# A cap of six on the gathered rows in flight in an expert stage

## The chip, the cores and the metric

The kernel runs on one core of a Trainium2 chip. The metric is the device time of one launch in microseconds (us); the runs of a kernel are compared by their median. Engines are named as the profile names them: PE is TensorE, PEld its weight loads, DVE is VectorE, ACT is ScalarE, POOL is GpSimd, SP is SyncE, which issues the plain DMAs.

## The reference

One inference step of a two-layer backbone over 128 context tokens and 512 latent tokens of width 1024. Each layer mixes tokens in four branches and then runs an expert retrieval (PEER). Only the retrieval matters here. For a token, eight heads choose 16 of 16384 experts each, so 128 picks; `h` is the token's modulated row:

```python
qh = (xb @ wq).reshape(t, PEER_HEADS, 2, half)
s = jnp.einsum('thpd,hpnd->thpn', qh, keys)
sv, si = lax.top_k(s, PEER_TOPK)
...
best, pos = lax.top_k(cand, PEER_TOPK)
e = jnp.take_along_axis(cidx, pos, -1)
g = jax.nn.softmax(best, -1)
act = jax.nn.gelu(jnp.einsum('thkd,td->thk', u_tab[e], xb))
return jnp.einsum('thk,thkd->td', (g * act), v_tab[e])
```

So each token reads 128 rows of `u_tab` for a dot product each, and 128 rows of `v_tab` for a weighted sum. A LayerNorm of the residual follows.

## The kernel before, in words

The program is a chain of stages with a barrier between them, in a loop over the two layers: modulation, projection, attention, scans, merge, the query projection, a routing stage for the first token tile, and then five expert stages, one for each tile of 128 tokens (tile 0 is the context, tiles 1 to 4 are latent). `build` writes three copies of the expert stage: the first tile, the loop body for tiles 1 to 3, and the last tile.

An expert stage (`expert_stage`, from L566) holds one token per partition. A gather is one indirect DMA on GpSimd's queue (L605): for pick `n` it brings 128 rows of 1024 float32 values, one row for each partition, 512 KB in all. Gathers 0 to 127 read the u table, 128 to 255 the v table. They go into a ring of 16 buffers (`SLOTS`, L563); buffer `n % 16` has a semaphore `s_rows[n % 16]` of its own, which is raised by 16 when a gather has landed and is never reset between tiles, so the value that is waited for is worked out from the tile's number (`turn`, in a register).

GpSimd's order: it waits for the tile's indices (`s_idx`), then issues gather after gather. Before gather `n`, from 16 on, it waits until DVE has used row `n - 16` (`s_used`, L613). In the first tile of a layer it issues gathers 0 to 15 itself at the start. In every tile but the last it ends with the first 16 gathers of the next tile (L616 to L619), with indices that the routing has made meanwhile (`route.s.idx`, L616) and the same wait for a used row (L618); so the later tiles begin with 16 rows in place. The stage ends with a drain (L583), the clearing of the stage's semaphores by GpSimd (L78) and a barrier (L79).

DVE's order: it waits for the stage's loads (x, shift, scale, gate, gamma, beta and the weights g, all through `s_in`), works out `h` (L641, L642), and then takes the rows in order. For each u row it waits for the arrival (L645) and does one multiply-and-sum (L654). Then come a few small operations for the activation, and for each v row one multiply-add into one of two sums (L672, L675). From row 20 on, before every sixth row, DVE does one portion of the routing of the next tile (`Route.vector`, L469 and on: top-16 searches at L476 to L480, wide operations at L508 to L513). The last tile has no routing. At the end come the sum, the residual and the norm (L553 to L560, L681 to L683).

SP issues the stage's loads at its start, eight of the expert stage and five of the routing (through `Loads`, L103), and later the stores. PE and ACT have a few operations of the routing.

Of the kernel before, what the change touches and what calls it, by code (L numbers as in the profile page):

```python
# [32 lines left out]
PICKS = HEADS * TOPK  # L33
# [527 lines left out]


SLOTS = 16  # L563


def expert_stage(nc, e, l, i, row, s_rows, first, last):  # L566
# [3 lines left out]
    route_next = not last  # L570
    per_tile = 2 * PICKS // SLOTS
    turn = l * TILES + i
    with Stage(nc, "expert") as st:
# [5 lines left out]
        stats, mv = st.sb("stats", [P, 2, 6]), st.sb("mv", [P, 5])  # L579
        s_idx, s_in, s_used, s_dve, s_cub, s_tanh, s_var, s_std, s_x, s_out = (  # L580
            st.sem(n) for n in ("idx", "in", "used", "dve", "cub", "tanh", "var", "std", "x", "out"))
        route = Route(st, e, l, i + 1) if route_next else None
        with nc.Block() as block:  # L583
            @block.sync
            def _(sp):
                sp.dma_start(idx[:], rows(e.EIDX, i * P)).then_inc(s_idx, 16)
                ld = Loads(sp, s_in)
                ld(x[:], rows(e.X, i * P))
                for buf, part in ((shift, 3), (scale, 4), (gate, 5)):
                    ld(buf[:], e.MOD[i, part * D:(part + 1) * D].partition_broadcast(P))  # L590
                ld(gamma[:], e.ln2_g[l].partition_broadcast(P))
                ld(beta[:], e.ln2_b[l].partition_broadcast(P))
                ld(g[:], rows(e.G, i * P))
                if route_next:
                    route.load(sp)
                    route.store(sp)
                sp.wait_ge(s_x, 1)
                sp.dma_start(rows(e.X, i * P), sums[:, 0, :]).then_inc(s_out, 16)
                sp.wait_ge(s_out, 16)

            @block.gpsimd
            def _(pool):
                def gather(n, idx):
                    k = n % PICKS
                    pool.indirect_dma_start(  # L605
                        out=row[:, n % SLOTS, :], out_offset=None, in_=e.peer_u if n < PICKS else e.peer_v,
                        in_offset=bass.IndirectOffsetOnAxis(ap=idx[:, k:k + 1], axis=0),
                    ).then_inc(s_rows[n % SLOTS], 16)

                pool.wait_ge(s_idx, 16)  # L610
                for n in range(0 if first else SLOTS, 2 * PICKS):
                    if n >= SLOTS:
                        pool.wait_ge(s_used, n - SLOTS + 1)  # L613
                    gather(n, idx)
                if route_next:
                    pool.wait_ge(route.s.idx, 1)  # L616
                    for n in range(SLOTS):
                        pool.wait_ge(s_used, 2 * PICKS - SLOTS + n + 1)  # L618
                        gather(n, route.idx)  # L619

# [1776 lines left out]
def build(nc, e):  # L2397

    with ExitStack() as ctx:
        s_rows = [ctx.enter_context(nc.semaphore(f"rows{n}")) for n in range(SLOTS)]  # L2400
        start_stage(nc, e)
        with nc.Fori(0, DEPTH) as l:
            mod_stage(nc, e, l)
            project_stage(nc, e, l, 0, e.w_in[l], IN_W, e.PR[ROW_LAT:ROW_LAT + LAT, :], e.PR[ROW_CTX:ROW_CTX + CTX, :])
            attention_stage(nc, e, l)
            scan_pass(nc, e, l)
            rwkv_pass(nc, e, l)
            merge_stage(nc, e, l)
            project_stage(nc, e, l, 3, e.peer_wq[l], 2 * HEADS * HALF, e.QH[CTX:, :], e.QH[0:CTX, :])
            route_stage(nc, e, l, 0)  # L2410
            with Stage(nc, "experts") as st:
                row = st.sb("row", [P, SLOTS, D])
                expert_stage(nc, e, l, 0, row, s_rows, first=True, last=False)
                with nc.Fori(1, TILES - 1) as i:
                    expert_stage(nc, e, l, i, row, s_rows, first=False, last=False)
                expert_stage(nc, e, l, TILES - 1, row, s_rows, first=False, last=True)
        end_stage(nc, e)
# [53 lines left out]
```

## Time and profile before

| what | us |
|---|---|
| runs shown: median (lowest to highest, 3 runs) | 10878.56 (10846.09 to 10887.49) |
| the profiled execution's own time | 10818.12 |
| its span, first to last instruction | 10816.3 |
| DVE busy | 6603.6 (61% of the span) |
| PE busy | 4858.8 (45%) |
| POOL busy | 4387.3 (41%) |
| gathers of the v rows (L605), GpSimd busy | 1341.6, 1280 of them |
| multiply-and-sum of the u rows (L654), DVE busy | 1520.3, 1280 of them |
| multiply-add of the v rows (L675), DVE busy | 1566.2, 1260 of them |
| DVE waiting for u rows (L654) | 79.4 |

The page divides the span into 40 slices of 270 us and shows each engine's busy share in tenths. The view by stretch gives each engine's busy time and number of instructions in a piece of the span, then PE's granted clock, the mean busy share of the 16 DMA engines and what they moved in GB/s. The view of a line gives the count, the least, median and greatest duration in ns, the first and last start, and for DMAs the time from issue to landing. The view of waits gives the total, the count and the longest of each. The view in order of time gives start, duration and, in brackets, the idle time before and what ended it. A name with a q (POOLq) is an engine's sequencer, whose instructions do not count as busy.

### The profile page before, as it was taken

The numbers are of one execution on the slowest core, as the hardware profiler recorded it, in microseconds if no ns is written. First come the engines' busy times: TensorE is split into PE (matmuls) and PEld (weight loads), VectorE is DVE, ScalarE is ACT, GpSimd is POOL, SyncE is SP. The second block draws the span as 40 slices with busy tenths as digits, with TensorE's granted clock in tenths as the row PEclk, the third lists the DMA queues.
The fourth block names the chain that finished last, engine by engine and source line by source line (L and its number), as shares of the span: only waits on it lengthen the run. The fifth ranks groups of instructions, "written<-read, shape, count | busy, mean of one in ns | idle before, by whom it ended". The sixth has DMA issues, their size and how long they took to land. (4 is left out here: it accounts for less than half of the span.)

```text
span 10816.3 us, 76763 instructions
## 1 busy us (share of the span) xinstructions
PE 4858.8 (45%) x26538; PEld 3927.8 (36%) x26538; DVE 6603.6 (61%) x8819; ACT 1270.2 (12%) x1946; POOL 4387.3 (41%) x2958
## 2 busy tenths in 40 slices
PE   6998286388771000000069982854887710000000
PEld 2886286278441000000038862853784410000000
DVE  3332565622246989989933326756223479999889
ACT  0002233212100000000000022422121000000000
POOL 1330322322014776776713303223220147767766
PEclk8996598578886555555589955986778855555555
DMA  4331311300325989989943312113003259989889
GB/s 162 115 123 38 112 36 59 137 30 28 136 82 202 363 322 327 353 322 336 381 155 124 116 34 111 52 61 120 30 28 145 77 217 354 334 325 360 322 323 376
DMA packets 625924, 1981.55 MB, mean 183 GB/s; under 512 B 73173, under 2 KB 97109, under 8 KB 618713
## 3 DMA queue, kind: packets, MB, share of 16 engines
q0 software_dynamic: 368640, 1342.34, 33.5%
q1 hardware_dynamic: 256906, 634.53, 16.1%
q8 instruction: 194, 3.18, 0.1%
q14 instruction: 184, 1.51, 0.0%
HBM read 1831.58 MB, written 151.36 MB: 183 GB/s over the span
## 5 line engine op out<-in xcount | busy, mean ns | idle before, releaser
L605 POOL DMA_INDIRECT experts_row<-in_peer_u,expert_idx x1152 | 1490.1, 1294 | 857.8 <-issue 347.8
L654 DVE CUSTOM_DVE_ANT_0 expert_junk<-experts_row,expert_h 128x1024 f32<-128x1024 f32 x1280 | 1520.3, 1225 | 104.0 <-DMA experts_row<-in_peer_u,expert_idx 79.4
L675 DVE SCALAR_TENSOR_TENSOR expert_sums<-experts_row,expert_wt,expert_sums 128x1024 f32<-128x1024 f32 x1260 | 1566.2, 1302 | 8.1 <-DMA experts_row<-in_peer_v,expert_idx 3.1
L605 POOL DMA_INDIRECT experts_row<-in_peer_v,expert_idx x1280 | 1341.6, 1048 | 440.7 <-issue 377.8
L334 POOL TENSOR_TENSOR proj_wl<-proj_w,proj_wh 128x4096 fp32r<-128x4096 f32 (+1 forms) x56 | 499.8, 8925 | 2221.9 <-DVE proj_wh L382 2221.9
L444 PE MATMUL expert_pt<-expert_ident,expert_q 128*128 128x128 f32 x128 | 28.8, 418 | 2638.2 <-DMA expert_iota<-in_iota 2638.2
L444 PEld LDWEIGHTS expert_pt<-expert_ident,expert_q 128*128 128x128 f32 x128 | 26.2, 225 | 2639.7 <-DMA expert_iota<-in_iota 2639.7
L311 PE MATMUL proj_ps<-proj_wl,proj_hT 128*128 128x512 f32 (+1 forms) x2240 | 881.8, 394 | 97.3 <-POOL proj_wl L334 97.3
L311 PE MATMUL proj_ps<-proj_wh,proj_hT 128*128 128x512 f32 (+1 forms) x2240 | 881.2, 393 | 0.0
L311 PE MATMUL proj_ps<-proj_wh,proj_hTl 128*128 128x512 f32 (+1 forms) x2240 | 880.8, 393 | 0.0
L187 PE MATMUL mod_ps<-mod_w,mod_c_in 128*2 128x512 f32 x384 | 175.9, 618 | 809.6 <-DMA mod_w<-in_w_mod 809.6
L324 DVE COPY proj_o<-proj_ps 128x512 f32<-128x512 f32 (+1 forms) x112 | 76.8, 685 | 747.3 <-PE proj_ps L311 747.3
L1691 POOL TENSOR_TENSOR scan_kl<-scan_hkT,scan_ex 128x1024 f32<-128x1024 f32 x70 | 178.7, 2553 | 826.4 <-ACT scan_ex L1656 826.4
L311 PEld LDWEIGHTS proj_ps<-proj_wl,proj_hT 128*128 128x128 f32 x2240 | 424.3, 189 | 194.6 <-issue 98.8
L311 PEld LDWEIGHTS proj_ps<-proj_wh,proj_hT 128*128 128x128 f32 x2240 | 424.3, 189 | 95.9
L311 PEld LDWEIGHTS proj_ps<-proj_wh,proj_hTl 128*128 128x128 f32 x2240 | 424.1, 189 | 96.1
L378 DVE SCALAR_TENSOR_TENSOR proj_dist<-proj_w 128x2048 f32<-128x2048 f32 (+1 forms) x112 | 288.3, 2574 | 240.4 <-PE proj_ps L311 237.9
L2229 POOL TENSOR_TENSOR rw_lev<-rw_nm,rres_levels 128x1024 f32<-128x1024 f32 x140 | 356.6, 2564 | 188.4 <-PE rw_ps L2143 167.1
L187 PEld LDWEIGHTS mod_ps<-mod_w,mod_c_in 128*2 128x2 f32 x384 | 32.3, 87 | 951.5 <-issue 923.7
L2263 DVE TENSOR_TENSOR rw_invT<-rw_invT,rw_ps 128x512 f32<-128x512 f32 x120 | 82.6, 688 | 483.4 <-PE rw_ps L2152 483.4
L2219 POOL TENSOR_TENSOR rw_kd<-rw_x,rw_dec 128x1024 f32<-128x1024 f32 x10 | 23.7, 2367 | 781.6 <-ACT rw_emid L2192 781.6
L324 ACT COPY proj_o<-proj_ps 128x512 f32<-128x512 f32 (+1 forms) x168 | 97.9, 582 | 1954.7 <-PE proj_ps L311 1954.7
(485 smaller groups left out, 11256.9 us busy)
## 6 DMA issues: line engine op xcount, KB each, us to landing
proj_w<-in_w_in SPq DMA_DIRECT2D x46, 2048.0 KB, 9.8
mod_w<-in_w_mod SPq DMA_DIRECT2D x24, 2048.0 KB, 7.7
scratch_PR<-proj_o SPq DMA_DIRECT2D x46, 1024.0 KB, 5.3
rprep_xs<-scratch_PR SPq DMA_DIRECT2D x30, 928.0 KB, 12.8
gprep_xs<-scratch_PR SPq DMA_DIRECT2D x30, 768.0 KB, 7.8
scratch_RQ<-rprep_res SPq DMA_DIRECT2D x10, 2304.0 KB, 7.3
merge_gates<-scratch_PR SPq DMA_DIRECT2D x10, 2048.0 KB, 7.4
experts_row<-in_peer_v,expert_idx POOLq DMA_INDIRECT x1280, 6.5
```

The source lines that it names most:

```text
L187: mm = pe.matmul(ps[0:2, j % 2, :], c_in[:, k, :], w[:, j % 2, k, :], start=(k == 0), stop=(k == KD - 1))
L311: mm = pe.matmul(ps[:, m, 0:width], ours[:, k, m * P:(m + 1) * P], theirs[:, b, k, 0:width], start=(k == 0 and n_product == 0), stop=(k == ...
L324: copy(o[:, b, m, 0:width], ps[:, m, 0:width]).then_inc(s, 1)
L334: pool.tensor_tensor(w_low[:, b, :, cols], w[:, b, :, cols], w_high[:, b, :, cols], ALU.subtract).then_inc(s_low, 1)
L378: dve.scalar_tensor_tensor(out=dist[:, :, cols], in0=w[:, b, blocks, cols], scalar=4097.0, in1=w[:, b, blocks, cols], op0=ALU.mult, op1=AL ...
L444: t = pe.transpose(self.pt[:, b // 4, (b % 4) * P:(b % 4 + 1) * P], self.q[:, b, :], self.ident[:])
L605: pool.indirect_dma_start(out=row[:, n % SLOTS, :], out_offset=None, in_=e.peer_u if n < PICKS else e.peer_v, in_offset=bass.IndirectOffse ...
L654: dve.tensor_tensor_reduce(junk[:, n % 2], row[:, n % SLOTS, :], h[:], 1.0, 0.0, ALU.mult, ALU.add, hid[:, n:n + 1]).then_inc(s_used, 1)
L675: ins = dve.scalar_tensor_tensor(out=acc, in0=row[:, n % SLOTS, :], scalar=wt[:, k:k + 1], in1=acc, op0=ALU.mult, op1=ALU.add)
L1691: pool.tensor_tensor(kl[:, v % 2], hkT[:], ex[:, v % 2], ALU.mult).then_inc(h.kl, 1)
L2229: pool.tensor_tensor(of_dir(lev[:, v % 2], d), of_dir(nm, d), over8(r.levels[:, v, d, :]), ALU.mult).then_inc(sd[d].lev, 1)
L2263: dve.tensor_tensor(part, part, change, ALU.add).then_inc(sd[d].xt, 1)
```

## The change

Before gather `n` GpSimd waits until gather `n - 6` has landed. The wait is tied to an instruction of its own that raises a new semaphore `landed` by one; nobody waits for that semaphore. It stands before all gathers of a stage from number 6 on in the first tile and from 16 on in the later ones, and before the 16 gathers for the next tile. Gathers 0 to 15 of a first tile also repeat the wait for the indices, which were waited for already. The number of buffers, the wait for a used row and the order of the gathers stay.

```diff
 SLOTS = 16
+IN_FLIGHT = 6
...
+        s_landed = st.sem("landed")
...
+                def landed(n):
+                    pool.wait_ge(s_rows[n % SLOTS], turn * (16 * per_tile) + 16 * (n // SLOTS + 1))
+                    pool.sem_inc(s_landed, 1)
+
                 pool.wait_ge(s_idx, 16)
                 for n in range(0 if first else SLOTS, 2 * PICKS):
+                    if n >= IN_FLIGHT:
+                        landed(n - IN_FLIGHT)
                     if n >= SLOTS:
                         pool.wait_ge(s_used, n - SLOTS + 1)
+                    else:
+                        pool.wait_ge(s_idx, 16)
                     gather(n, idx)
                 if route_next:
                     pool.wait_ge(route.s.idx, 1)
                     for n in range(SLOTS):
+                        landed(2 * PICKS + n - IN_FLIGHT)
                         pool.wait_ge(s_used, 2 * PICKS - SLOTS + n + 1)
                         gather(n, route.idx)
```

## Rows read from the trace of the kernel before

**Rows 1.** The page: the span, and DVE's busy tenths in 40 slices.

```profile
span 10816.3 us, 76763 instructions
...
DVE  3332565622246989989933326756223479999889
```

**Rows 2.** Busy time by stretch, layer 0: first loads, then half tiles.

```profile
core 0: us, PE busy (x) PEld busy (x) DVE busy (x) ACT busy (x) POOL busy (x), PEclk, DMA share, GB/s
3379.50:3394.00 14.50, 0.00 (x0) 0.00 (x0) 0.07 (x1) 0.00 (x0) 11.14 (x12) 0.50 1.01 374
...
3396.60:3585.10 188.50, 7.16 (x48) 6.97 (x48) 180.02 (x392) 4.69 (x8) 153.13 (x117) 0.52 0.95 349
...
3809.80:4002.20 192.40, 8.46 (x48) 8.28 (x48) 180.17 (x392) 5.97 (x9) 155.30 (x116) 0.52 0.89 310
4006.80:4196.00 189.20, 0.00 (x0) 0.00 (x0) 187.33 (x197) 1.59 (x2) 140.88 (x137) 0.50 0.99 374
...
5229.00:5392.50 163.50, 0.00 (x0) 0.00 (x0) 161.70 (x129) 0.89 (x1) 119.84 (x122) 0.50 1.01 398
```

**Rows 3.** DVE's longest waits in the expert stage of layer 0: us, times, longest.

```profile
DVE expert_h L641 <- DMA expert_g<-scratch_G: 94.2, 5, 20.8
DVE expert_junk L654 <- DMA experts_row<-in_peer_u,expert_idx: 36.0, 68, 1.4
```

**Rows 4.** DVE's waits for rows: tiles 0, 1 of layer 0; tile 0 of layer 1.

```profile
DVE expert_junk L654 <- DMA experts_row<-in_peer_u,expert_idx: 4.2, 9, 0.9
...
DVE expert_junk L654 <- DMA experts_row<-in_peer_u,expert_idx: 8.3, 14, 1.1
...
DVE expert_junk L654 <- DMA experts_row<-in_peer_u,expert_idx: 6.3, 13, 0.9
```

**Rows 5.** Gathers (L605): 3407:3422, 3815:3900, 5229:5380 and 5013:5034 us.

```profile
L605 POOL DMA_INDIRECT experts_row<-in_peer_u,expert_idx x12: 937/972/1974, 3406.0 to 3421.0; - x12
...
DMA to landing us min/median/max: 14.2/14.3/15.2
...
L605 POOL DMA_INDIRECT experts_row<-in_peer_u,expert_idx x51: 933/1362/1995, 3813.3 to 3899.5; - x51
...
DMA to landing us min/median/max: 5.3/6.1/6.8
...
L605 POOL DMA_INDIRECT experts_row<-in_peer_v,expert_idx x118: 933/974/1915, 5228.4 to 5379.6; - x118
...
DMA to landing us min/median/max: 5.8/6.5/7.5
...
L605 POOL DMA_INDIRECT experts_row<-in_peer_u,expert_ridx x16: 933/937/940, 5014.1 to 5032.7; - x16
...
DMA to landing us min/median/max: 7.7/8.0/8.3
```

**Rows 6.** Order of time, DVE, first tile: two of its row operations.

```profile
3408.43 1.23 DVE L654 CUSTOM_DVE_ANT_0 expert_junk<-experts_row,expert_h 128x1024 f32<-128x1024 f32 x1
...
3419.95 1.23 DVE L654 CUSTOM_DVE_ANT_0 expert_junk<-experts_row,expert_h 128x1024 f32<-128x1024 f32 x1
```

**Rows 7.** Order of time, first tile: gathers beside DVE running back to back.

```profile
3434.11 1.22 DVE L654 CUSTOM_DVE_ANT_0 expert_junk<-experts_row,expert_h 128x1024 f32<-128x1024 f32 x1
...
3434.16 1.99 POOL L605 DMA_INDIRECT experts_row<-in_peer_u,expert_idx  x1 [0.30 <-issue]
...
3435.26 1.22 DVE L654 CUSTOM_DVE_ANT_0 expert_junk<-experts_row,expert_h 128x1024 f32<-128x1024 f32 x1
...
3436.45 1.99 POOL L605 DMA_INDIRECT experts_row<-in_peer_u,expert_idx  x1 [0.30 <-issue]
```

**Rows 8.** GpSimd's sequencer: L618, L78 at one tile's end; one gather after L618.

```profile
L618 POOLq EVENT_SEMAPHORE  x8: 17/17/17, 3760.2 to 10402.8; - x8
...
L78 POOLq EVENT_SEMAPHORE_RANGE_CLEAR  x21: 38/38/38, 3791.4 to 3792.7; - x21
...
3761.44 0.94 POOL L605 DMA_INDIRECT experts_row<-in_peer_u,expert_ridx  x1 [0.30 <-issue]
```

## The prediction

> **What bounds the kernel now.** I read the page first, then busy time by stretch, then the waits, then single gathers. The span is 10816.3 us, and DVE is at eight tenths or more from slice 14 to 20 and again from 34 to 40 [rows 1]: these are the two expert stages, one per layer, and only they are touched. Each holds five token tiles, and a tile has two halves of 128 gathered rows, which I call the u half (dot products, L654) and the v half (weighted sums, L675).
>
> By halves [rows 2]: the v half of the second tile is DVE's, busy 187.33 of 189.20 us. In the u halves DVE is busy 180 of 188.5 us (first tile) and 180 of 192.4 us (second); a large part of the rest is waiting for rows. In the v half of the last tile, which has no routing work beside it, the DMA share is 1.01 at 398 GB/s: the transfers set the pace. Over the first layer DVE waits 94.2 us for the loads at the five tile starts but only 36.0 us for gathered rows, in 68 waits [rows 3]. By tile these row waits are 4.2 us in the first tile of layer 0, 8.3 us in its second and 6.3 us in the first tile of layer 1 [rows 4]. So whatever the change does to gathers, it can win back or lose little while the rows keep coming; the question is whether they do.
>
> **How many are in flight.** Gathers in flight are the time to landing divided by the time between two issues [rows 5].
> - First tile, 3407 to 3422 us: 14.3 us to landing. Rows land 1.28 us apart, read off DVE, which there takes each row as it lands: 3408.43 to 3419.95 is nine rows, 11.52 / 9 [rows 6]. That is 14.3 / 1.28 = 11.2 in flight. The cap of six binds.
> - Second tile, u half: 6.1 us to landing, 50 issues from 3813.3 to 3899.5, or 1.72 us each: 3.5 in flight. It does not bind.
> - Last tile, v half: 6.5 us, 117 issues in 151.2 us, or 1.29 us: 5.0 in flight. It does not bind, by about one issue.
> - The 16 gathers made for the next tile: 8.0 us, 15 issues in 18.6 us, or 1.24 us: 6.5 in flight. It binds by about half an issue, under 1 us a gather, and these rows are not read until after the tile change, whose loads alone cost DVE 94.2 / 5 = 18.8 us [rows 3]. Cost nothing; if that cover were gone, at most 8.3 - 6 x 1.28 = 0.6 us once a tile.
>
> **The change, part by part.**
>
> *The extra instruction.* Before a gather GpSimd now runs one wait-and-increment. 2548 of the 2560 gathers have it (all but the first six of each layer). The nearest row is the semaphore wait on L618, which already stands before one gather in each of eight tiles: it takes 17 ns, starts at 3760.2 while the gather before it still runs, and the gather behind it starts at 3761.44 after the usual 0.30 us [rows 8]. So GpSimd's sequencer does it beside the running gather: zero. The far end is its full price in a row of sequencer instructions, 21 clears from 3791.4 to 3792.7, 1.3 / 20 = 0.065 us [rows 8]. I take zero because that row is the same instruction in the same place; the far end is a rival below. The register sum for the wait's target is needed once per 16 gathers and goes the same way. A new semaphore adds one clear per tile: 10 x 0.065 = 0.65 us.
>
> *The wait, where it does not bind.* Behind it stand the gather and its wait for a free slot; DVE waits for the row. Where the sixth-last row landed before the previous gather began, no issue moves. That is so in the u halves of all but the first tile of a layer and in the last tile: zero.
>
> *The wait, where it binds: the first tile of each layer.* Here 16 gathers go out while the stage's own loads (shift, scale, gate, queries, keys) use the same DMA engines, whose share is 1.01 from 3379.5 to 3394 [rows 2]. The queue grows to 11.2 and is worked off only later, since GpSimd is slower than the transfers once DVE runs back to back: a gather that starts just after a DVE operation (3434.11 and 3434.16) takes 1.99 us, ending after the next DVE start at 3435.26, and the next one starts at 3436.45, so 2.29 us per gather against 1.28 us per landing [rows 6, 7]. The deep queue is a store of rows that covers this stretch. Capping it at six throws away 11.2 - 6 = 5.2 rows of lead, 5.2 x 1.28 = 6.7 us. It does not slow the landings themselves: six queued rows are 6 x 1.28 = 7.7 us of transfer, above the 6.1 us that a gather took with 3.5 in flight [rows 5].
>
> What is late next is DVE at the end of that u half, which has no slack (it already waits 4.2 and 6.3 us there). The loss is at most the whole lead, 6.7 us. At least it is what the second tile shows, which never has such a lead: 192.4 - 188.5 = 3.9 us [rows 2]. I take 5 us, near the middle, because a starved DVE gives GpSimd some of it back: in the stretch of rows 6 the median gather takes 0.97 us, not 1.99 [rows 5]. Two layers: 10 us. The v half behind it is DVE's own and passes the delay on.
>
> A rule bears on what a held gather costs. The row shows that GpSimd next to a DVE that is busy 99% of a v half with two-input operations takes 140.88 / 137 = 1.03 us per gather [rows 2], so it is mostly not blocked. The Trainium skill's "SBUF — State Buffer", section "Who interferes with whom", says that the second of the two to issue fully blocks until the first is done. By that rule each gather released in the middle of a DVE operation would take up to 1.99 instead of 0.94 us; for the twelve or so held gathers per layer that is 12.6 us, 25 us in all, on top of the 10, and the forecast would be 10914 us. The u half bears the rule out, the v half does not; I keep the rows' 10 us.
>
> Sum: 0 + 0.65 + 10 = about 11 us on the profiled execution's 10818.1 us (span 10816.3). That execution is 60 us below the median of the three runs, 10878.56 (10846.09 to 10887.49). Put on the median: 10878.6 + 11 = **10889 us**, +0.1%. About 0.5%, 54 us, is what a measurement of this kernel can tell from no change.
>
> **Rivals.**
> 1. *The extra instruction is not hidden* (slower). Its place is GpSimd between two gathers; the price is up to 0.065 us. It tells where GpSimd sets the pace: some 116 gathers in each of eight u halves beside routing (7.5 us each, 60 us), and the two last tiles, where the cycle of 0.94 + 0.30 + 0.065 = 1.305 us would pass the landing's 1.28: 0.025 x 240 x 2 = 12 us. With the 11 above 83 us: 10962 us. It decides from (54 - 11) / (8 x 116 + 480) = 0.03 us exposed per gather. For it: nothing in this trace shows an increment between gathers, only a wait. Against it: eight times out of eight the wait is free. 0.15.
> 2. *Shorter queues help* (faster). The loads of a first tile stand in the same DMA engines as up to eleven gathers, and DVE waits 20.8 us for them against (94.2 - 20.8) / 4 = 18.4 us at the other starts [rows 3]: 2.4 us per layer. If gathers released by landings also fell into step with DVE and every row wait vanished, 36.0 x 2 = 72 us more: 10878.6 - 77 = 10802 us. Against it: in the first 6 x 1.24 = 7.4 us, before six are out, nothing changes, and six rows still stand before the loads; in the other u halves the wait is idle, so no start moves. 0.07. "DMA: Bandwidth & Descriptors" of the Trainium skill, section "SWDGE vs HWDGE vs iDMA", says that each DMA engine takes turns between the queues that feed it; by that a shorter gather queue frees nothing for the loads while it is not empty, and the gain would be 0. No row here separates that from service in order of arrival.
> 3. *It hardly acts.* The lead of the first tile is rebuilt elsewhere or the cap is only reached for the prefetch: 10879 us, within noise of my forecast. For it: in eight tiles of ten the cap is idle. Against it: 11.2 in flight twice. 0.16.
>
> **How the numbers follow.** My forecast has 0.62, the rivals 0.15, 0.07 and 0.16. Forecast and third rival are both within 0.5%; of the first rival a small part stays under 54 us and of the second as well, so same 0.80, slower 0.14, faster 0.06. The range: down to 10845, no cost and the lowest run seen; up to 10965, which takes in the first rival at its full price and, below it, the blocked gathers of the rule. What is left out is most of the second rival and anything worse than the first.
>
> **What would show it.** In the changed profile: in the first tile's stretch from 3407 us on, time to landing near 6 to 8 us instead of 14.3 and gathers that wait for a landing; its u half longer by 4 to 7 us with more DVE waits on rows; the u half of the second tile still 192 us and the last v half still 163.5; the gap before a gather still 0.30 us where nothing binds. Wrong: a gap of 0.36 us or more everywhere (rival 1), a u half of the second tile below 188 us or a tile start clearly under 18 us (rival 2), or more than 6 in flight in the first tile.

## The result, and the profile after

| | before | after |
|---|---|---|
| median of 20 runs each, us | 10863.38 | 10886.1 |
| lowest to highest, us | 10837.11 to 10890.34 | 10846.81 to 10916.4 |
| the profiled execution's own time, us | 10818.12 | 10846.81 |
| ratio of the times, 95% interval | 1 | 1.0024 [1.0013, 1.0036] |

The changed kernel is slower by 0.24%, some 26 us: within the 0.5% of the forecast, but more than nothing, and more than twice the 11 us of its sum. The profiled execution of the kernel before lies 19 us under the lowest of its twenty runs, and that of the changed kernel is the lowest of its own, so the two traces can be set side by side. Their spans differ by 28.7 us. In the changed kernel's lines the gather is L607, its new wait-and-increment L614, the u row operation L665 and the v row operation L686.

The page of the changed kernel, as [rows 1]: the span and DVE's busy tenths.

```profile
span 10845.0 us, 79483 instructions
...
DVE  3332575622247989989933326656223479999888
```

The same two expert stages fill slices 14 to 20 and 34 to 40, and the last slice has gone from 9 to 8. Busy time by stretch, layer 0, as [rows 2]: u half of the first tile, u half and v half of the second, v half of the last.

```profile
core 0: us, PE busy (x) PEld busy (x) DVE busy (x) ACT busy (x) POOL busy (x), PEclk, DMA share, GB/s
3395.00:3590.80 195.80, 7.91 (x48) 7.72 (x48) 181.47 (x392) 4.68 (x8) 155.53 (x123) 0.52 0.94 339
3815.40:4009.80 194.40, 7.35 (x48) 7.16 (x48) 180.73 (x392) 5.97 (x9) 157.85 (x116) 0.52 0.88 307
4015.50:4203.30 187.80, 0.00 (x0) 0.00 (x0) 186.09 (x193) 1.59 (x2) 140.75 (x134) 0.50 0.98 372
5234.10:5409.70 175.60, 0.00 (x0) 0.00 (x0) 162.05 (x129) 0.58 (x1) 129.20 (x124) 0.50 0.98 375
```

Two stretches have grown, each with DVE's work unchanged. The first tile's u half went from 188.5 to 195.8 us. The last tile's v half went from 163.5 to 175.6 us, and it moved 375 GB/s instead of 398. The second tile's halves are within 2 us of before.

To add this up I take from the records of DVE's row operations, for each of the ten tiles, the u half (start of its first row operation to start of its last), the v half (start of the first to end of the last), and the tile's start (the stretch before the first row operation, in which DVE waits for the loads):

| us, both layers together | before | after | difference |
|---|---|---|---|
| first tiles, u halves | 379.0 | 389.9 | +10.9 |
| six tiles between, u halves | 1154.0 | 1150.7 | -3.3 |
| last tiles, u halves | 338.6 | 342.8 | +4.2 |
| last tiles, v halves | 326.4 | 344.8 | +18.4 |
| all other v halves | 1504.2 | 1502.2 | -2.0 |
| ten tile starts | 168.9 | 162.0 | -6.9 |
| both expert stages | 4041.6 | 4063.7 | +22.1 |

So 22.1 of the 28.7 us lie in the expert stages: about 11 more in the first tiles' u halves and 23 more in the last tiles, less some 11 in the rest (0.8 more between the halves and at the tile ends included). The other 6.6 us lie outside the two expert stages, in code that the change does not touch.

DVE's waits in layer 0, as [rows 3], with the v rows beside them:

```profile
DVE expert_h L652 <- DMA expert_g<-scratch_G: 92.5, 5, 19.4
DVE expert_junk L665 <- DMA experts_row<-in_peer_u,expert_idx: 41.4, 87, 1.5
DVE expert_sums L686 <- DMA experts_row<-in_peer_v,expert_idx: 12.9, 27, 1.2
```

The waits for loads are about as before. The waits for v rows are new: over the whole span the page has 19.7 us of them before L686, where the kernel before had 3.1 us before the same operation. By tile, as [rows 4] (first tile of layer 0, its second, first tile of layer 1):

```profile
L665 DVE CUSTOM_DVE_ANT_0 expert_junk<-experts_row,expert_h x128: 1214/1224/1294, 3394.9 to 3590.7; 128x1024 f32<-128x1024 f32 x128
...
  DMA experts_row<-in_peer_u,expert_idx: 9.7, 21
...
  DMA experts_row<-in_peer_u,expert_idx: 9.5, 19
...
  DMA experts_row<-in_peer_u,expert_idx: 8.4, 15
```

The first tile waits 9.7 us instead of 4.2. The gathers, as [rows 5]: first tile, last tile's v half, and the 16 for the next tile.

```profile
L607 POOL DMA_INDIRECT experts_row<-in_peer_u,expert_idx x12: 962/976/987, 3406.0 to 3420.1; - x12
...
DMA to landing us min/median/max: 6.6/6.6/7.0
...
L607 POOL DMA_INDIRECT experts_row<-in_peer_v,expert_idx x124: 933/974/1818, 5233.2 to 5401.9; - x124
...
DMA to landing us min/median/max: 4.6/6.5/6.7
...
L607 POOL DMA_INDIRECT experts_row<-in_peer_u,expert_ridx x16: 933/937/940, 5020.4 to 5039.0; - x16
...
DMA to landing us min/median/max: 6.2/6.5/6.7
```

In the first tile a gather now lands after 6.6 us instead of 14.3; at 14.1 / 11 = 1.28 us from start to start that is 5.2 in flight where there were 11.2. The 16 for the next tile land after 6.5 us instead of 8.0 and take the same 18.6 us.

Last, what the wait does. In order of time, GpSimd: the first gathers held in the first tile, then two places of the last tiles (layer 0 and layer 1).

```profile
3384.93 0.94 POOL L607 DMA_INDIRECT experts_row<-in_peer_u,expert_idx  x1 [0.31 <-issue]
3388.26 0.94 POOL L607 DMA_INDIRECT experts_row<-in_peer_u,expert_idx  x1 [2.39 <-DMA experts_row<-in_peer_u,expert_idx]
3390.82 0.94 POOL L607 DMA_INDIRECT experts_row<-in_peer_u,expert_idx  x1 [1.62 <-DMA experts_row<-in_peer_u,expert_idx]
...
5225.56 0.96 POOL L607 DMA_INDIRECT experts_row<-in_peer_v,expert_idx  x1 [0.30 <-issue]
5228.93 1.44 POOL L607 DMA_INDIRECT experts_row<-in_peer_v,expert_idx  x1 [2.42 <-DVE expert_hid L665]
...
10771.00 0.98 POOL L607 DMA_INDIRECT experts_row<-in_peer_v,expert_idx  x1 [0.30 <-issue]
10774.32 1.17 POOL L607 DMA_INDIRECT experts_row<-in_peer_v,expert_idx  x1 [2.34 <-DMA experts_row<-in_peer_v,expert_idx]
```

The first three are the cap at work: gather 6 starts only after gather 0 has landed. The other four were not forecast. They are gathers 128 and 129 of the first layer's last tile and 226 and 227 of the second's, and before 129 and 227 GpSimd idles 2.42 and 2.34 us. The releasers named are only the last events before; the row whose buffer gather 129 takes, 113, had been used some ten rows earlier. The landing that it waits for is that of row 123, which DVE took at 5225.77, 0.03 us after it:

```profile
5225.77 1.23 DVE L665 CUSTOM_DVE_ANT_0 expert_junk<-experts_row,expert_h 128x1024 f32<-128x1024 f32 x1
```

So gather 129 starts 5228.93 - 5225.77 + 0.03 = 3.19 us after the landing that it waits for. A held gather usually starts 0.80 us after it (the least value in nine of the ten tiles, by the landing records). The same 3.19 us stands at 129 and 227 in both last tiles. After such a pause the flow is thinner for a while; the view of L607 for the two stretches that follow the first pause:

```profile
L607 POOL DMA_INDIRECT experts_row<-in_peer_v,expert_idx x40: 937/967/1818, 5240.2 to 5296.0; - x40
...
DMA to landing us min/median/max: 5.3/6.3/6.6
...
L607 POOL DMA_INDIRECT experts_row<-in_peer_v,expert_idx x47: 936/974/993, 5300.0 to 5358.8; - x47
...
DMA to landing us min/median/max: 6.4/6.5/6.5
```

From 5240 to 5296 a gather starts every 55.8 / 39 = 1.43 us with 6.3 / 1.43 = 4.4 in flight; from 5300 on every 58.8 / 46 = 1.28 us with 5.1. The 39 slow ones cost 0.15 us each, 6 us, on top of the 2.1 us of the pause.

What is slower there is the gather itself. GpSimd's busy time in the two stretches, and in each one gather beside a row operation of DVE:

```profile
core 0: us, POOL busy (x), PEclk, DMA share, GB/s
5240.20:5297.00 56.80, 44.87 (x40) 0.50 0.98 365
5300.00:5359.80 59.80, 45.71 (x47) 0.50 1.03 410
...
5248.06 1.28 DVE L686 SCALAR_TENSOR_TENSOR expert_sums<-experts_row,expert_wt,expert_sums 128x1024 f32<-128x1024 f32 x1 [0.61 <-DMA experts_row<-in_peer_v,expert_idx]
5248.56 1.59 POOL L607 DMA_INDIRECT experts_row<-in_peer_v,expert_idx  x1 [0.30 <-issue]
...
5320.35 0.97 POOL L607 DMA_INDIRECT experts_row<-in_peer_v,expert_idx  x1 [0.30 <-issue]
5320.51 1.28 DVE L686 SCALAR_TENSOR_TENSOR expert_sums<-experts_row,expert_wt,expert_sums 128x1024 f32<-128x1024 f32 x1
```

In the slow stretch GpSimd is busy 44.87 / 40 = 1.12 us per gather, in the other 45.71 / 47 = 0.97 us. In both it idles only the usual 0.30 us before each, so in the slow stretch the pace is that of GpSimd's longer gathers, and not of the transfers. The gather at 5248.56 starts 0.50 us into an operation of DVE that ends at 5249.34, and ends 0.81 us after it, at 5250.15. The gather at 5320.35 starts 0.16 us before the operation then running ends (DVE goes straight on to the next at 5320.51), and also ends 0.81 us after it. By the records this holds for every gather over 1.05 us in the last tiles, from the second that the stage issues, of all fourteen traces of this case, 1933 of them: each began inside a DVE operation and ended 0.80 to 0.85 us after it. Of the 12.3 us that the last v half of layer 0 has grown by, 4.2 us are GpSimd's waits and 8.1 us longer gathers; in layer 1 it is 2.9 and 3.0 us of 6.0.

### The profile page after: what moved, and what is told of

Read it like the earlier page. It is cut to its first block and busy times, and to the rows that moved or that the text cites. A ratio compares the mean times of both kernels' runs of the same rounds, so it can differ in the third digit from the quotient of the medians.

```text
span 10845.0 us, 79483 instructions
## 1 busy us (share of the span) xinstructions
PE 4864.0 (45%) x26538; PEld 3935.4 (36%) x26538; DVE 6600.9 (61%) x8819; ACT 1269.3 (12%) x1946; POOL 4403.6 (41%) x2958
## 5 line engine op out<-in xcount | busy, mean ns | idle before, releaser
L607 POOL DMA_INDIRECT experts_row<-in_peer_u,expert_idx x1152 | 1483.9, 1288 | 855.9 <-issue 307.9
L665 DVE CUSTOM_DVE_ANT_0 expert_junk<-experts_row,expert_h 128x1024 f32<-128x1024 f32 x1280 | 1522.6, 1225 | 113.5 <-DMA experts_row<-in_peer_u,expert_idx 88.9
L686 DVE SCALAR_TENSOR_TENSOR expert_sums<-experts_row,expert_wt,expert_sums 128x1024 f32<-128x1024 f32 x1260 | 1564.9, 1299 | 25.6 <-DMA experts_row<-in_peer_v,expert_idx 19.7
L607 POOL DMA_INDIRECT experts_row<-in_peer_v,expert_idx x1280 | 1360.4, 1063 | 446.8 <-issue 310.9
```

What stands on the lines that cost most here:

```text
L607: pool.indirect_dma_start(out=row[:, n % SLOTS, :], out_offset=None, in_=e.peer_u if n < PICKS else e.peer_v, in_offset=bass.IndirectOffse ...
L665: dve.tensor_tensor_reduce(junk[:, n % 2], row[:, n % SLOTS, :], h[:], 1.0, 0.0, ALU.mult, ALU.add, hid[:, n:n + 1]).then_inc(s_used, 1)
L686: ins = dve.scalar_tensor_tensor(out=acc, in0=row[:, n % SLOTS, :], scalar=wt[:, k:k + 1], in1=acc, op0=ALU.mult, op1=ALU.add)
```

## The experiments

Twelve kernels ran, four at a time on one chip, each four with their own runs of the kernel before. The first four ask whether the added instructions or the cap make the loss, and in which tiles; the next four size the cap in the last tiles; the last four ask about the pauses and about the lead of the first tile. The ratio is against the kernel before of the same four, from twelve runs of each kernel except the cap of 4 (five) and the one marked; the halves are read as above from one trace each, layer 0 first.

| kernel | median us | ratio [95%] | u half, first tiles | v half, last tiles |
|---|---|---|---|---|
| cap of 16 | 10860.28 | 0.9996 [0.9981, 1.0012] | 190.0, 190.2 | 182.6, 164.0 |
| cap in the first tiles only | 10851.78 | 0.9992 [0.9975, 1.0009] | 195.7, 193.4 | 163.2, 163.2 |
| cap in all but the last tiles | 10861.38 | 1.0004 [0.9989, 1.0019] | 194.6, 193.6 | 172.7, 162.3 |
| cap of 16, waits doubled | 10856.09 | 0.9988 [0.9973, 1.0003] | 190.8, 188.4 | 163.3, 163.3 |
| the changed kernel again | 10878.69 | 1.0021 [1.0007, 1.0036] | 194.5, 193.5 | 174.5, 171.8 |
| cap of 6, last tiles only | 10878.56 | 1.0020 [1.0007, 1.0034] | 190.1, 191.2 | 182.9, 187.5 |
| cap of 4, last tiles only | 11011.05 | 1.0148 [1.0130, 1.0166] | 187.8, 193.0 | 217.4, 218.9 |
| cap of 8 everywhere | 10857.62 | 1.0012 [0.9998, 1.0026] | 191.6, 191.2 | 163.2, 163.4 |
| last tiles, not at the two places | 10849.97 | 0.9997 [0.9980, 1.0013] | 190.1, 189.7 | 182.8, 163.3 |
| cap of 7, last tiles only | 10873.48 | 1.0010 [0.9995, 1.0025] | 190.2, 191.0 | 175.7, 171.6 |
| last tiles only, waits doubled | 10873.83 (one run) | | 190.4, 191.7 | 182.6, 177.6 |
| cap only on gathers 6 to 15 | 10870.11 | 1.0013 [0.9995, 1.0031] | 193.7, 192.9 | 182.8, 168.6 |

**A cap of 16.** All the instructions of the change, but a wait that the ring of 16 implies anyway.

```diff
-IN_FLIGHT = 6
+IN_FLIGHT = 16
```

> Keeps the added instruction before every gather from number 16 on, but has it wait for the landing of the sixteenth-last row, which must have been used anyway: the instruction without the cap. Theory A (the loss has two parts: in the first tile of a layer the cap takes away the lead of rows; in the last tile GpSimd's sequencer, with twice the instructions, pauses at gathers 129 and 227 and loses rows that nothing gives back): the first tiles' u halves are as before, 188 to 191 us; the pauses of about 2.3 us at gathers 129 and 227 of the last tiles stay, their v halves take 168 to 176 us; about 15 to 20 us over the kernel before, ratio 1.0015 to 1.002. Theory B (in the last tile it is the cap itself that bites): no pauses, v halves of 163.5 us, ratio 1.000. Theory C (each added instruction costs GpSimd up to 0.065 us): the gap before every gather grows from 0.30 to 0.36 us, u halves of all tiles longer, ratio 1.005 or more.

The time is that of the kernel before. So the loss is made by the size of the cap, and not by the some 2500 instructions. The trace also warns: the v half of its last tile of layer 0 took 182.6 us without any pause at 129 or 227, and DVE waited for v rows there (the row is for the whole span):

```profile
DVE expert_sums L686 <- DMA experts_row<-in_peer_v,expert_idx: 21.6, 43, 1.0
```

A last tile can thus run in the thinner flow without a pause. One trace of a last tile proves little; the medians have to decide.

**The cap in the first tiles only.**

```diff
-                    if n >= IN_FLIGHT:
+                    if first and n >= IN_FLIGHT:
...
-                        landed(2 * PICKS + n - IN_FLIGHT)
+                        if first:
+                            landed(2 * PICKS + n - IN_FLIGHT)
```

> The cap of six with its instruction in the first tile of each layer alone, and before the 16 gathers that this tile makes for the next. Theory A: the first tiles' u halves take 194 to 196 us as in the changed kernel, DVE begins them about 2 us sooner after the stage's start than before, the last tiles' v halves take 163.5 us as before; about 8 us over the kernel before, ratio 1.0005 to 1.001. Theory B: the same first tiles, the same last tiles. Theory C: 2 of 10 tiles with the instruction, ratio 1.001.

The u halves are as long as in the changed kernel. The time shows nothing: the 8 to 10 us that the trace has are 0.0008 to 0.0009, at the upper end of the interval.

**The cap in all but the last tiles.**

```diff
-                    if n >= IN_FLIGHT:
+                    if not last and n >= IN_FLIGHT:
```

> The changed kernel without the added instruction and the cap in the last tile of each layer. Theory A and theory B: the last tiles go back to 163.5 us in the v half and 165 to 174 us in the u half, which gives back some 20 us of the change's 24; ratio to before 1.0005 to 1.001. It tells the last tile's share. Theory C: ratio 1.003 to 1.004, since eight of ten tiles still have it. If the last tile is not the place of the loss, the ratio stays at 1.0024.

1.0004: most of the loss went with the last tiles' cap, though the interval still reaches 1.0019. The trace misses the expectation in one tile: without any cap there the last v halves took 172.7 and 162.3 us.

**A cap of 16 with two waits before each gather.**

```diff
-IN_FLIGHT = 6
+IN_FLIGHT = 16
...
                         landed(n - IN_FLIGHT)
+                        landed(n - IN_FLIGHT)
...
                         landed(2 * PICKS + n - IN_FLIGHT)
+                        landed(2 * PICKS + n - IN_FLIGHT)
```

> As the first of these (wait for the sixteenth-last row), with the added instruction twice: three instructions of GpSimd's sequencer per gather instead of two. Theory A: pauses come after a fixed number of instructions, so the distance of 98 gathers between pauses becomes about 65: gathers near 91, 157 and 222 of the last tile; three pauses in place of two, u and v half of the last tiles each longer by 5 to 12 us; ratio 1.002 to 1.004. If the pauses hang on the gathers and not on the instructions, they stay at 129 and 227. Theory B: ratio 1.000. Theory C: twice the exposed price, ratio 1.01.

Some 5000 added instructions cost nothing, and no pause moved or came. What remained was that the cap of six itself costs time in the last tiles. That became theory D, with chance as its rival.

**The changed kernel again** (no edit).

> The changed kernel once more, beside the three variants below on the same chip. If the cap of six costs what the first measurement said, 1.001 to 1.0035 of the kernel before (10 to 38 us more). Of that the first tiles hold about 11 us (u halves 195 and 194 us instead of 188.5 and 190.5). In the trace: pauses of GpSimd's sequencer of over 1 us at gathers 129 and 227 of both last tiles. If the first measurement was a matter of the chip it ran on, 1.000.

The loss is there again, on another chip than that of the first four, and so are the pauses at 129 and 227 in both last tiles (2.42, 2.36, 2.33 and 2.34 us).

**The cap of six in the last tiles only.**

```diff
-                    if n >= IN_FLIGHT:
+                    if last and n >= IN_FLIGHT:
...
-                        landed(2 * PICKS + n - IN_FLIGHT)
```

> The cap of six stands only in the last tile of each layer. Theory D (the rest of the loss, some 15 us, is made by the cap in the two last tiles): ratio 1.0008 to 1.002, first tiles as before (188 to 191 us, 14 us to landing), last v halves 167 to 177 us each instead of 163.3, GpSimd's pauses at gathers 129 and 227. Rival E (the last tiles' times differ from run to run whatever the cap, between four and five gathers in flight): ratio 0.999 to 1.0005, v halves anywhere between 163 and 183 us, and no pattern.

1.0020: two tiles of ten, 480 of the 2548 waits, carry about the whole loss. The v halves came out longer than expected (182.9 and 187.5), and the profiled run is the slowest of its twelve. The u half of layer 0's last tile took 195.0 us there, before any pause. The pause at 129 in layer 1, in order of time:

```profile
10727.76 0.97 POOL L607 DMA_INDIRECT experts_row<-in_peer_v,expert_idx  x1 [0.30 <-issue]
10731.15 1.43 POOL L607 DMA_INDIRECT experts_row<-in_peer_v,expert_idx  x1 [2.42 <-DVE expert_hid L664]
```

**A cap of four in the last tiles only.** The edit of the last experiment, and:

```diff
-IN_FLIGHT = 6
+IN_FLIGHT = 4
```

> A cap of four, only in the last tiles: the dose. Where four are in flight every gather waits for the fourth-last landing; with a time to landing near 5 us and 0.8 us from landing to the released gather's start, (5 + 0.8) / 4 = 1.45 us a row instead of 1.28: 0.17 x 250 = 42 us per last tile, 85 us in all, ratio near 1.007 (1.004 to 1.010) under theory D. Under rival E, in which four are in flight part of the time anyway, at most 1.003.

157 us, nearly twice what was expected, and far beyond what chance in four or five in flight could give. The size was off because a gather is slower when it is held. L607, v half of the last tile of layer 1:

```profile
L607 POOL DMA_INDIRECT experts_row<-in_peer_v,expert_idx x120: 933/1287/1960, 10736.3 to 10939.7; - x120
...
  DMA experts_row<-in_peer_v,expert_idx: 26.9, 26
...
DMA to landing us min/median/max: 4.4/5.7/6.7
```

The median gather takes 1.29 us on GpSimd instead of 0.97, a row comes every 203.4 / 119 = 1.71 us, and the landing takes 5.7 us instead of the 5 that I put in. The longer gather follows from the row operations: a held gather starts 0.80 us after a landing, when DVE is some 0.78 us into its 1.28 us operation on that row, and ends 0.81 us after that operation, which makes 1.28 - 0.78 + 0.81 = 1.31 us. The pauses at 129 and 227 again end 3.19 us after the landing that is waited for, here the fourth-last.

**A cap of eight everywhere.**

```diff
-IN_FLIGHT = 6
+IN_FLIGHT = 8
```

> A cap of eight everywhere: in the first tiles 11.2 - 8 = 3.2 rows of lead are lost instead of 5.2, so their u halves come to about 192 us (half of the loss); in the last tiles, where five are in flight, the cap has three gathers of room. Theory D: last v halves 163 to 165 us, no pauses at 129 and 227, ratio 0.9985 to 1.0008. If the cap costs through the extra instruction at each gather, whatever its size, ratio near 1.002 as with six.

The first tile of layer 0 is in between, as expected (191.6 us; 9.2 us to landing, 17.0 / 13 = 1.31 us from start to start, 7.0 in flight); that of layer 1, 191.2 us, cannot be told from no cap. The last tiles are clean: gather 227 of layer 1 starts after the usual gap.

```profile
L607 POOL DMA_INDIRECT experts_row<-in_peer_u,expert_idx x14: 968/976/1195, 3427.8 to 3444.8; - x14
...
DMA to landing us min/median/max: 9.1/9.2/9.5
...
10781.78 0.97 POOL L607 DMA_INDIRECT experts_row<-in_peer_v,expert_idx  x1 [0.31 <-issue]
10783.06 0.97 POOL L607 DMA_INDIRECT experts_row<-in_peer_v,expert_idx  x1 [0.30 <-issue]
```

The median of 1.0012 lies above the expected end, 1.0008, and its interval takes in both no loss and that of six; the time of this run settles nothing.

**The cap of six in the last tiles, but not at the two places.**

```diff
 IN_FLIGHT = 6
+SKIP = (*range(126, 135), *range(224, 233))
...
-                    if n >= IN_FLIGHT:
+                    if last and n >= IN_FLIGHT and n not in SKIP:
...
-                        landed(2 * PICKS + n - IN_FLIGHT)
```

> The cap of six only in the last tiles, but not before gathers 126 to 134 and 224 to 232. Theory P (the loss comes from the two pauses, in which the gather starts 3.19 us after the landing that it waits for instead of 0.80, and from the slow stretch that follows each): no pauses over 1 us, last v halves 163 to 166 us, ratio 0.9990 to 1.0010, about 15 us below the kernel with the cap at every gather of the last tile. Theory R (a cap of six leaves too little room everywhere in a last tile, the pauses are only where it is seen): v halves still 170 to 187 us and ratio still 1.0012 to 1.003.

Of some 240 waits per last tile 18 are gone, and by the medians the loss with them: 0.9997, where the cap at every gather gave 1.0020 in the four before (the intervals overlap between 1.0007 and 1.0013). Gather 227 of layer 1, in order of time (the gather is L608 here):

```profile
10782.15 0.98 POOL L608 DMA_INDIRECT experts_row<-in_peer_v,expert_idx  x1 [0.30 <-issue]
10783.43 0.97 POOL L608 DMA_INDIRECT experts_row<-in_peer_v,expert_idx  x1 [0.31 <-issue]
```

The v half of layer 1 is back at 163.3 us. That of layer 0 was 182.8 us, a miss of the expectation: no pause, but the thinner flow from within the u half on, as in the run with a cap of 16.

**A cap of seven in the last tiles only.** As with the cap of four, but:

```diff
-IN_FLIGHT = 6
+IN_FLIGHT = 7
```

> A cap of seven, only in the last tiles. The landing that is waited for comes one row, 1.28 us, earlier. Theory P: at gathers 129 and 227 the start is still 3.19 us after that landing, which is 3.19 - 1.28 = 1.91 us after the sixth-last one instead of the usual 1.09 to 1.15, so the gap grows by 0.8 us instead of 2.0 to 2.1; ratio between that of a cap of six (1.002) and none: 0.9995 to 1.0015. With a cap of eight the same sum gives 0.63 us, below 1.09, and there was no pause.

The gaps are 1.13 and 1.07 us in layer 0, 1.14 and 1.07 in layer 1: 0.8 us above the usual 0.30, as worked out, and again 3.19 us after the landing waited for. Gather 227 of layer 1:

```profile
10785.77 0.97 POOL L607 DMA_INDIRECT experts_row<-in_peer_v,expert_idx  x1 [0.30 <-issue]
10787.82 1.78 POOL L607 DMA_INDIRECT experts_row<-in_peer_v,expert_idx  x1 [1.07 <-DVE expert_sums L685]
```

The ratio, 1.0010, stands between none and six, but its interval holds both.

**The cap of six in the last tiles with two waits before each gather.**

```diff
-                    if n >= IN_FLIGHT:
+                    if last and n >= IN_FLIGHT:
+                        landed(n - IN_FLIGHT)
...
-                        landed(2 * PICKS + n - IN_FLIGHT)
```

> The cap of six only in the last tiles, with two wait-and-increment instructions before each gather instead of one. If the pauses sit at a place in the instruction stream, they move to about half the count from the stage's start (near gathers 70 and 120, and more of them); if they sit at the gather's own count, they stay at 129 and 227. If an instruction costs time when the cap is close to binding, the start after a landing grows from 0.80 us to 0.85 or more.

The pauses stay at 129 and 227, so they do not sit at a place in the instruction stream; they go with the gather's count. They end 3.28 us after the landing instead of 3.19: the second instruction costs 0.09 us where the cap binds. Gather 227 of layer 1:

```profile
10793.38 1.10 POOL L607 DMA_INDIRECT experts_row<-in_peer_v,expert_idx  x1 [0.30 <-issue]
10796.92 1.92 POOL L607 DMA_INDIRECT experts_row<-in_peer_v,expert_idx  x1 [2.45 <-DVE expert_sums L686]
```

**The cap only on gathers 6 to 15 of a first tile.**

```diff
-                    if n >= IN_FLIGHT:
+                    if first and IN_FLIGHT <= n < SLOTS:
...
-                        landed(2 * PICKS + n - IN_FLIGHT)
```

> The cap of six only for gathers 6 to 15 of the first tile of each layer, where the lead is built up. If the lost lead is what lengthens the first u half, the u half is as with the cap throughout: 193.4 to 195.8 us instead of 188.5 and 190.5, and the ratio 0.9995 to 1.0015. If it is the later gathers of that half, held one by one, the u half is back at 188 to 191 us. The last tiles are untouched: no pauses at 129 and 227.

Ten held gathers make most of the loss of a first tile. In layer 0 the u half is 193.7 us, where the eight kernels without a cap of six or eight in the first tile have 187.8 to 190.8 (mean 189.7) and the four with it there throughout 194.5 to 195.8 (mean 195.2): 4.0 of 5.4 us. In layer 1 it is 192.9, against means of 190.7 and 193.7, but the eight reach up to 193.0, so there it shows little. The time says nothing (1.0013 [0.9995, 1.0031]): in this trace the last v halves, which have no cap here, took 182.8 and 168.6 us.

## Why the prediction was right or wrong

The forecast was 10889 us, and the median came out at 10886.1. That is closer than the reasoning: the kernel before measured 10863.38 beside it, 15 us below the median that I started from, so the loss was 23 us by the medians (26 by the ratio) and not 11. That the number is so close is luck: the higher starting point made up for the missing part. The class, within 0.5%, was right, and a term was missing.

*The first tiles: right.* I took 5 us each for 5.2 rows of lost lead. By the means given with the last experiment (four traces with the cap there, eight without) the loss is 195.2 - 189.7 = 5.4 us in layer 0 and 193.7 - 190.7 = 3.0 in layer 1, 8.4 us instead of 10. The medians do not show it: the cap in the first tiles alone gave 0.9992, in all but the last 1.0004. The time to landing came to 6.6 us ("6 to 8"), the u half grew by 7.3 and 3.7 us in the changed kernel's own trace ("4 to 7"), and holding only the gathers that build the lead up gives most of it in layer 0. A cap of eight, with 7.0 in flight, lies between there.

*The last tiles: the step that failed.* "Where the sixth-last row landed before the previous gather began, no issue moves. That is so in the u halves of all but the first tile of a layer and in the last tile: zero." In the last tile I had 5.0 in flight on average and called the cap idle "by about one issue"; the sign "the last v half still 163.5" failed with 175.6 us. An average was the wrong measure. Where five are in flight, a gather there starts 1.09 to 1.15 us after the sixth-last landing, and a held one 0.80 us after it, so the room is 0.3 us. At gathers 129 and 227 the step from the landing to the start takes 3.19 us, and the room is gone by some 2 us (0.8 us where the flow is already thin, as at 129 in layer 1), four times in the kernel. Then comes the part that makes it dear: the pause leaves three or four in flight, and now gathers begin inside DVE's row operations, wait for their end and take up to 1.8 us. The flow runs at 1.43 instead of 1.28 us a row until it has five again.

The runs show this in four ways. The cap in the last tiles alone gives 1.0020, against 1.0021 and 1.0024 for the whole change. Taking it from 18 gathers around the two places gives 0.9997. The gap follows the cap's size as 3.19 us after the landing says (up to 2.1 us more than usual with six, 0.8 with seven, none with eight, where 3.19 - 2 x 1.28 = 0.63 us is inside the usual 1.09). And over the traces the v halves of the ten last tiles with the two pauses (caps of six and seven) took 169.3 to 187.5 us, mean 176.9, those of the sixteen without them 162.3 to 182.8, mean 167.8, while the u halves, nearly all before the first pause, have means of 175.9 and 173.9. That is some 9 us a tile and 18 us in the kernel, which with the 8.4 us of the first tiles comes to about the 26 us of the ratio. What is missing for a closed account is a comparison of the skipped and the full cap on one chip.

*The extra instruction: right.* I took zero with a far end of 0.065 us. With a cap of 16 the ratio is 0.9996 with one instruction per gather and 0.9988 with two, so the first rival is out. Where the cap binds, a second one costs 0.09 us at the two places.

*The u halves between and the 16 for the next tile: right.* 1150.7 / 6 = 191.8 us against 192.3, and 18.6 us for the 16 as before, though some of them waited.

*The rule about ports: it acts, but mostly in another place.* I kept the rows' 10 us against 10914 us by the Trainium skill's "SBUF — State Buffer", section "Who interferes with whom", with its full blocking of the later one. The traces agree with it: the 1933 gathers over 1.05 us in the last tiles all began inside a DVE operation and ended 0.80 to 0.85 us after it. In the first tiles it cost little. Of the 15 gathers held there by the cap (I had put 24), ten began inside a DVE operation and took 1.24 to 1.98 us, 5.8 us over 0.94 in all and not 25; over the stretch GpSimd was busy 155.53 / 123 = 1.26 us per gather, against 153.13 / 117 = 1.31 before [rows 2]. In the last tiles, for which I had put nothing, it made 8.1 + 3.0 = 11 of the 18 us. "Mostly not blocked", which I read from 1.03 us per gather in the second tile's v half, was a misreading: 100 of those 128 gathers start within 0.08 us of the start of a DVE operation, and not in its midst. That the rule's total, 10914 - 10878 = 36 us, is as near to the measured 26 as my 11 is, is chance, since it was reckoned for other gathers.

*The second rival: no sign.* DVE's wait for the loads of the first tiles fell from 20.8 and 21.2 us to 19.4 and 19.7, but the seven other traces without a low cap in those tiles have 19.3 to 20.2 (mean 19.7), with gathers that land after 16.4 us in the one with a cap of 16, and the five with a cap of six 19.2 to 20.2 (mean 19.6). So shorter queues bring the loads no sooner that can be told, and a part of the 6.9 us of the tile starts belongs to the one trace of the kernel before. That agrees with turns between queues, as "DMA: Bandwidth & Descriptors" of the Trainium skill has it in "SWDGE vs HWDGE vs iDMA".

*The third rival* had the idle eight tiles right and the last two wrong, as I did.

No version faster than the kernel before came in sight: caps of 8 and 16 are level with it at best.

## What to carry to other kernels

A cap on transfers in flight has to be compared with the room at the tightest single issue, not with the mean in flight: take the start of each issue, subtract the landing that it would wait for, and see what is left above the shortest landing-to-issue time. Here a cap three above the mean in flight left no pause, and one of two above left 0.8 us. A lost 2 us is not paid once where it puts the issuing engine out of step with another: here the gathers after it started inside DVE's operations and waited for their end, for 20 rows and more. The gather's own time (1.12 us against 0.97) and GpSimd's idle time before it (0.30 us in both) told what set the pace; the share of the DMA engines hardly differed (0.98 and 1.03).

## What the runs showed of the hardware that was not expected

Before gathers 129 and 227 of a last tile (its stage starts at gather 16, so it has issued 113 and 211 by then), 3.19 us pass between the landing that is waited for and the start of the gather, 2.39 us more than the usual 0.80. It is the same with a cap of 4, 6 and 7, it stays at these counts when the instructions before each gather are doubled, and in the 3 us before gather 227 GpSimd's sequencer shows only two of the waits-and-increments, at their two ends:

```profile
L614 POOLq EVENT_SEMAPHORE  x2: 17/17/17, 10771.2 to 10774.1; - x2
```

In the first of the two places the same 3.19 us stand in four of the six tiles between as well, whose halves are no longer for it. In the kernel before nothing is seen of it in a last tile; but in its six tiles between gather 227 starts 0.73 us after the end of the one before it, where most have 0.30, and with a cap of 16 that is 1.04 us with one wait-and-increment and 1.14 with two. What GpSimd does in this time was not found, and why it depends on the count is open.

A gather that begins inside a row operation of DVE ends 0.81 us after that operation's end, however early in it it began: it took 0.97 us from 0.16 us before the end and 1.59 us from 0.78 us before. In the last tiles of all fourteen traces 4627 gathers start more than 0.1 us into a row operation and more than 0.15 us before its end, and every one ends 0.80 to 0.85 us after it. Those that start within 0.1 us of the operation's start go either way: some take 0.94 us, others up to 1.99. So the same stream of gathers runs at 1.28 us a row with 5.1 in flight, at 1.43 with 4.4, and at 147.1 / 90 = 1.63 with 5.9 / 1.63 = 3.6, with GpSimd idle 0.30 us before each gather in all three. The last of these:

```profile
L607 POOL DMA_INDIRECT experts_row<-in_peer_u,expert_idx x91: 933/1332/1990, 5126.6 to 5273.7; - x91
...
DMA to landing us min/median/max: 4.8/5.9/6.6
```

This is in the u half of layer 0's last tile, under a cap of six in the last tiles only. Every last tile begins thin: when its first gathers start, only two or three earlier ones are still under way. Of the sixteen tiles without the pauses thirteen reached five earlier ones, the pace of 1.28 us, between gather 50 and gather 209, and from then on none fell below it for more than 22 gathers; three never reached it in their tile, which gave the v halves of 182.6 and 182.8 us. What decides when a tile gets there was not tried.
